# Gates of the dense expert mixer: added cell by cell into a zeroed DRAM table by indirect DMAs, in place of one-hot products on TensorE

## The diff under test

The one-hot stage goes (`one_hot`, `apply_gate`, `place_gates`, `turn_choice`, `choice_out`, `gates_out`). Each layer has a table `gate_table[l]` of 128x128x384 float32 in DRAM, filled with zeros earlier in the layer by 16 transfers from DRAM to DRAM. VectorE computes for every choice of a dense token the number of its cell, and GpSimd issues, for each of 3 tiles and 128 choices, one indirect DMA that adds 128 gates of 4 bytes to 128 cells: 384 per layer. They are set between the gathers of the picks, 8 or 5 behind each pick, and after every 16 GpSimd waits for all that it has issued for the tile, since two heads may choose one expert. `pace` now has 24 picks in each of the first three stages of 32 steps. The v half loads its gates from the table in blocks of 4 experts.

```diff
+def zero_gates(sp, m, l, parts):
+    sp.wait_ge(m.zeros_landed, 16 * (ZERO_WORDS // 768))
+    rows = m.gate_table[l].rearrange("(c i) j t -> c (i j t)", c=ZERO_PARTS)
+    for part in parts:
+        sp.dma_start(rows[part].rearrange("(p n) -> p n", p=P), m.zeros).then_inc(m.gates_zeroed, 16)
...
 def pace(i):
     stage, r = divmod(i, STAGE)
     if i < 0:
         return FIRST_PICKS if i == -1 else 0
-    if stage == 0:
-        return 12 + 9 * (r + 1) // 8
-    if stage in (1, 2):
-        return 48 + 16 * (stage - 1) + (r + 1) // 2
+    if stage < 3:
+        return FIRST_PICKS + 24 * stage + 3 * (r + 1) // 4
     if stage == 3:
-        return 80 + 9 * (r + 1) // 8
-    return 116 + 6 * (i - STEPS + 1) // 5
+        return 84 + 21 * (r + 1) // 16
+    return 126 + 9 * (i - STEPS + 1) // 8
...
+def scatters_after(k):
+    out = []
+    for t, each in ((0, 8), (1, 8), (2, 5)):
+        first = picks_by(STAGE * (t + 1) + 1)
+        out += [(t, c) for c in range(max(0, each * (k - first)), min(P, each * (k - first + 1)))]
+    return out
...
-    VBLOCK, ABLOCK, GBLOCK = 2, 4, 8
+    VBLOCK, ABLOCK, GBLOCK = 2, 4, 4
...
+            def add_gates(t, c):
+                pool.wait_ge(S.decoded, GATHERED + t + 1)
+                if c % ROUNDS == 0 and c > 0:
+                    pool.wait_ge(S.gates_added[t], 16 * c)
+                at = bass.IndirectOffsetOnAxis(dense_index[:, t, c:c + 1], 0)
+                pool.indirect_dma_start(gate_cells, at, dense_gate[:, t, c:c + 1], None, compute_op=ALU.add)\
+                    .then_inc(S.gates_added[t], 16)
...
+            pool.wait_ge(m.gates_zeroed, 16 * ZERO_PARTS * (l + 1))
...
             for k in range(PICKS + LAG):
                 ...
                 if k + U_ROWS < PICKS:
                     pool.wait_ge(S.dotted, k + 1)
                     u_gather(k + U_ROWS)
...
                     v_gather(p + V_ROWS)
+                for t, c in scatters_after(k):
+                    add_gates(t, c)
...
             for i in range(STEPS):
                 dots_of(i)
-                if decode_at(i - 2) is not None and decode_at(i - 2)[1] == 2:
-                    turn_choice(decode_at(i - 2)[0])
-                for n in groups_at(i - 2):
-                    place_gates(n)
...
+                if dense >= 0:
+                    c(dve.tensor_scalar(row_f, pair[:, 0], float(s.E * ND), token[:, dense:dense + 1], ALU.mult, ALU.add))
+                    c(dve.scalar_tensor_tensor(dense_index[:, dense], pair[:, 1], float(ND), row_f, ALU.mult, ALU.add))
```

More of the change, by code:

```diff
@@ L128, in build @@
         m.act_rows = nc.dram_tensor("act_rows", [s.E, P, N], F32).ap()
-        m.gate_rows = nc.dram_tensor("gate_rows", [N // STRIPE, P, s.E, STRIPE], F32).ap()
+        m.gate_table = [nc.dram_tensor(f"gate_table{l}", [s.E, P, N - GATHERED * P], F32).ap() for l in range(s.DEPTH)]
+        m.zeros = nc.dram_tensor("zeros", [P, ZERO_WORDS], F32).ap()
         m.u_blocks = nc.dram_tensor("u_blocks", [s.DEPTH, s.E, P, D], F32).ap()
@@ L137, in build @@
         m.state_out = ctx.enter_context(nc.semaphore("state_out"))
+        m.zeros_landed = ctx.enter_context(nc.semaphore("zeros_landed"))
+        m.gates_zeroed = ctx.enter_context(nc.semaphore("gates_zeroed"))
         m.early = Early([ctx.enter_context(nc.semaphore(f"early_landed{i}")) for i in range(5)])
@@ L172 @@
 ARENA = 30720
+ZERO_AT, ZERO_WORDS = ARENA - 768, 3072
+ZERO_PARTS = 16
 def setup(nc, s, m, a, early):
-    with phase(nc, "landed const silu_ready raw_ready") as (block, S):
+    zero = m.arena[:, ZERO_AT:ARENA]
+    with phase(nc, "landed const silu_ready raw_ready zeros_made") as (block, S):
         raw = m.tail[:, 0:s.KD * 2].rearrange("p (k two) -> p k two", two=2)
@@ L184, in _ @@
             early(sp)
+            sp.wait_ge(S.zeros_made, 1)
+            for i in range(ZERO_WORDS // 768):
+                sp.dma_start(m.zeros[:, i * 768:(i + 1) * 768], zero).then_inc(m.zeros_landed, 16)
             sp.wait_ge(S.landed, 32)
@@ L197, in _ @@
             c = Chain(pool, S.const)
+            pool.memset(zero, 0.0).then_inc(S.zeros_made, 1)
             c(pool.memset(m.eps[:], 1e-6))
@@ L270, in load @@
                     copy_experts(sp, m, self.a, self.layer, [self.copy_before.index(p)])
+                    zero_gates(sp, m, self.layer, [self.copy_before.index(p)])
                 if part == 0:
@@ L1197 @@
 TURNED_AT = LATE_AT
-HOT_I_AT = TURNED_AT + 2 * 1024
-U_AT, U_SLOTS = HOT_I_AT + 2 * 1024, 3
+CHOICE_AT = TURNED_AT + 2 * 1024
+U_AT, U_SLOTS = CHOICE_AT + 2 * 1024, 3
 ACT_AT, ACT_SLOTS = U_AT + 3 * 1024, 2
 TOPK = 16
-HOT = 8
-STRIPE = 16
 GATHERED = 2
@@ L1243 @@
 FIRST_PICKS = 12
[L1246 to L1252, removed]
 def head_at(i):
@@ L1301, in peer @@
     ND, N0 = DENSE * P, GATHERED * P
-    GROUPS = P // HOT
-    TG = ND // STRIPE
     PICKS, HALVES = P * GATHERED, 16 * GATHERED
@@ L1324, in peer @@
     act_out = carve(ACT_AT, ACT_SLOTS * ND).rearrange("p (b n) -> p b n", b=ACT_SLOTS)
-    hot_i = carve(HOT_I_AT, 2 * HOT * P).rearrange("p (b t n) -> p b t n", b=2, t=HOT)
-    hot_j = m.scale[:].rearrange("p b (t n) -> p b t n", t=HOT)
-    gates = carve(0, 2 * P * STRIPE).rearrange("p (b i t) -> p b i t", b=2, t=STRIPE)
+    dense_index = carve(CHOICE_AT, DENSE * P).bitcast(U32).rearrange("p (t c) -> p t c", t=DENSE)
+    dense_gate = carve(CHOICE_AT + DENSE * P, DENSE * P).rearrange("p (t c) -> p t c", t=DENSE)
     y_sum = m.shift[:]
     assert ACT_AT + ACT_SLOTS * ND <= ARENA and LATE_AT + 2 * KD * 512 <= ARENA
-    VBLOCK, ABLOCK, GBLOCK = 2, 4, 8
+    VBLOCK, ABLOCK, GBLOCK = 2, 4, 4
     V_SLOTS = 4
     v_in = [carve(at, VBLOCK * D).rearrange("p (k d) -> p k d", k=VBLOCK) for at in (0, VBLOCK * D, U_AT, TURNED_AT)]
-    g_in = carve(4096, 2 * TG * GBLOCK * STRIPE).rearrange("p (b g i t) -> p b g i t", b=2, g=TG, i=GBLOCK)
-    w_in = [carve(HOT_I_AT, ABLOCK * ND).rearrange("p (k n) -> p k n", k=ABLOCK),
+    g_in = carve(4096, 2 * GBLOCK * ND).rearrange("p (b i t) -> p b i t", b=2, i=GBLOCK)
+    w_in = [carve(CHOICE_AT, ABLOCK * ND).rearrange("p (k n) -> p k n", k=ABLOCK),
             m.scale[:].rearrange("p b d -> p (b d)")[:, 0:ABLOCK * ND].rearrange("p (k n) -> p k n", k=ABLOCK)]
-    assert 4096 + 2 * TG * GBLOCK * STRIPE <= SCORES_WORDS
+    assert 4096 + 2 * GBLOCK * ND <= SCORES_WORDS
     work = m.h[:, GATHERED:T].rearrange("p t d -> p (t d)")
@@ L1366, in peer @@
     exp_sum = take(H)
-    iota = take(P)
-    chosen = take(3 * P).rearrange("p (s t) -> p s t", s=3)
+    token = take(DENSE)
     index = m.small[:, 0:256].bitcast(U32)
@@ L1371, in peer @@
     row_f = place[:, 0:P]
-    count = row_f.bitcast(mybir.dt.int32)
+    count = place[:, 0:DENSE].bitcast(mybir.dt.int32)
     dots = m.tail[:, 0:16].rearrange("p (b j) -> p b j", b=2)
@@ L1379, in peer @@
     v_table = a.peer_v.rearrange("l e d -> (l e) d")
+    gate_cells = m.gate_table[l].rearrange("i j t -> (i j t)").unsqueeze(1)
+    ROUNDS = 16
     CHUNKS = 2 * H
@@ L1384, in peer @@
     with phase(nc, f"q_full q_out s_full s_out keys_full keys_out w_landed*2 late_landed*2 u_landed*{U_SLOTS} u_ready dots_full "
-                   f"gelu_done act_stored*{ACT_SLOTS} iota_made chain_v soft_ready exp_ready decoded choice_full "
-                   "choice_out hot_ready gated gates_full gates_out gates_stored*2 dotted gelu_ready weight_ready "
+                   f"gelu_done act_stored*{ACT_SLOTS} iota_made chain_v soft_ready exp_ready decoded gates_added*3 dotted gelu_ready weight_ready "
                    "dve_added v_landed*4 w_in_landed*2 g_landed*2 weighed tile_done") as (block, S):
@@ L1415, in _ @@
             for n in range(TILES // VBLOCK):
[L1416 to L1425, removed]
                 if n % 2 == 0:
                     w = n // 2
+                    if w == 0:
+                        for t in range(DENSE):
+                            sp.wait_ge(S.gates_added[t], 16 * P)
+                    if w >= 2:
+                        sp.wait_ge(S.weighed, GBLOCK * (w - 1))
+                    sp.dma_start(g_in[:, w % 2], m.gate_table[l][w * GBLOCK:(w + 1) * GBLOCK].rearrange("i j t -> j i t"))\
+                        .then_inc(S.g_landed[w % 2], 16)
                     if w >= 2:
@@ L1450, in v_gather @@
                 pool.indirect_dma_start(v_rows[:, p % V_ROWS], None, v_table, at).then_inc(m.v_landed[p % V_ROWS], 16)
-            pool.iota(count, pattern=[[1, P]], base=0, channel_multiplier=0).then_inc(S.iota_made, 1)
+            def add_gates(t, c):
[5 more added lines that the diff above has]
+                    .then_inc(S.gates_added[t], 16)
+            pool.iota(count, pattern=[[P, DENSE]], base=0, channel_multiplier=1).then_inc(S.iota_made, 1)
             pool.wait_ge(S.iota_made, 1)
-            pool.tensor_copy(iota, count).then_inc(S.iota_made, 1)
+            pool.tensor_copy(token, count).then_inc(S.iota_made, 1)
+            pool.wait_ge(m.gates_zeroed, 16 * ZERO_PARTS * (l + 1))
```

(42 more changed lines are left out.)

## What the kernel has to compute

```python
def peer(h, w_q, subkeys, u_tab, v_tab):
    ...
    s1, i1 = lax.top_k(s[:, :, 0], PEER_TOPK)
    s2, i2 = lax.top_k(s[:, :, 1], PEER_TOPK)
    ...
    cidx = (i1[..., :, None] * N_KEYS + i2[..., None, :]).reshape(T, PEER_HEADS, PEER_TOPK * PEER_TOPK)
    sc, pos = lax.top_k(cand, PEER_TOPK)
    eidx = jnp.take_along_axis(cidx, pos, axis=-1)
    gate = jax.nn.softmax(sc, axis=-1).astype(h.dtype)
    ...
    def expert_block(args):
        xi, ei, gi = args
        a = jax.nn.gelu(jnp.einsum('td,tkd->tk', xi, u_tab[ei]), approximate=False)
        return jnp.einsum('tk,tkd->td', gi * a, v_tab[ei])
```

## Baseline

| | us |
|---|---|
| time, median of 3 runs | 4637.03 |
| the profiled execution: its time, its span | 4627.72, 4625.9 |
| PE busy in the span | 4218.2 (91%) |
| DVE busy | 3226.3 (70%) |
| ACT busy | 938.3 (20%) |
| POOL busy | 1364.0 (29%) |
| layer 0, dots half with gates placed, 1290 to 1490: PE, DVE, ACT, POOL busy; DMA share | 193.80, 177.90, 86.46, 29.03; 0.70 |
| layer 0, first part of the dots half, 894 to 1090: the same | 180.26, 177.60, 17.22, 71.81; 0.84 |
| layer 0, v half, 1704 to 2100: the same | 374.99, 237.57, 2.30, 196.80; 1.04 |

### Profiler output for the unedited kernel

One profiled execution on the slowest core, in us unless ns is written; L12 is line 12 of the kernel. 1 busy time (PEld: TensorE's weight loads), 2 busy tenths in 40 slices (PEclk: granted clock), 3 DMA queues, 4 the chain that ended last, 5 costly groups with the idle time before them and its releaser, 6 DMA issues. The chain is left out here.

```text
span 4625.9 us, 42071 instructions
## 1 busy us (share of the span) xinstructions
PE 4218.2 (91%) x14022; PEld 2370.9 (51%) x14022; DVE 3226.3 (70%) x5792; ACT 938.3 (20%) x2042; POOL 1364.0 (29%) x1267
## 2 busy tenths in 40 slices
PE   7997789899999999999988799989999999999997
PEld 2556757555656654444434344755565665444443
DVE  3885756899988975565653454689988886655655
ACT  1212212101535430000002342210253452000000
POOL 0003600233111344544521231024211143545442
PEclk9998889999999999999998799999999999999998
DMA  6875954687767899999969663568776699999995
GB/s 207 271 248 155 274 163 84 205 307 271 255 230 252 315 371 391 387 391 386 392 246 308 202 182 87 115 206 313 267 258 229 236 342 375 391 386 391 388 390 217
DMA packets 613062, 1281.92 MB, mean 277 GB/s; under 512 B 41784, under 2 KB 356280, under 8 KB 606574
## 3 DMA queue, kind: packets, MB, share of 16 engines
q1 hardware_dynamic: 405944, 627.91, 41.1%
q0 software_dynamic: 147456, 536.94, 32.5%
q10 hardware_dynamic: 59448, 114.40, 6.5%
HBM read 1174.96 MB, written 238.36 MB: 306 GB/s over the span
## 5 line engine op out<-in xcount | busy, mean ns | idle before, releaser
L1510 PE MATMUL ps<-hT,arena 128*128 128x384 f32 x4096 | 1377.0, 495 | 101.0 <-DVE arena L1741 100.7
L1510 PEld LDWEIGHTS ps<-hT,arena 128*128 128x128 f32 x4096 | 781.0, 194 | 644.4 <-DVE arena L1741 92.4
L1450 POOL DMA_INDIRECT arena<-in_peer_v,small x512 | 546.3, 1067 | 1412.5 <-DVE mod_shift L1768 1319.6
L1446 POOL DMA_INDIRECT arena<-in_peer_u,small x512 | 594.2, 1161 | 780.0 <-DVE tail L1750 452.4
L1557 PE MATMUL ps<-arena 128*128 128x512 f32 x1536 | 691.2, 611 | 84.8 <-DMA arena<-in_peer_v 84.8
L1557 PE MATMUL ps<-arena,mod_scale 128*128 128x512 f32 x1536 | 664.4, 592 | 0.0
L1768 DVE SCALAR_TENSOR_TENSOR mod_shift<-arena,tail,mod_shift 128x1024 f32<-128x1024 f32 x508 | 651.9, 1283 | 13.0 <-DVE h L1713 1.0
L1750 DVE CUSTOM_DVE_ANT_0 arena<-arena,h 128x1024 f32<-128x1024 f32 x512 | 617.0, 1214 | 13.4 <-DMA arena<-in_peer_u,small 10.6
L1557 PEld LDWEIGHTS ps<-arena 128*128 128x128 f32 x1536 | 298.9, 196 | 475.9 <-issue 474.4
L1557 PEld LDWEIGHTS ps<-arena,mod_scale 128*128 128x128 f32 x1536 | 291.8, 190 | 367.4 <-issue 367.4
L1775 DVE TENSOR_TENSOR arena<-arena 128x384 f32<-128x384 f32 x128 | 71.3, 557 | 535.9 <-DMA arena<-act_rows 535.9
(11 more groups left out here) (286 smaller groups left out, 3984.8 us busy)
## 6 DMA issues: line engine op xcount, KB each, us to landing
u_blocks<-in_peer_u SPq DMA_DIRECT2D x128, 1024.0 KB, 13.0
arena<-u_blocks SPq DMA_DIRECT2D x256, 512.0 KB, 5.4
arena<-in_peer_v SPq DMA_DIRECT2D x128, 1024.0 KB, 12.5
act_rows<-arena ACTq DMA_DIRECT2D x256, 192.0 KB, 3.8
gate_rows<-arena ACTq DMA_DIRECT2D x48, 1024.0 KB, 6.8
arena<-gate_rows SPq DMA_DIRECT2D x32, 1536.0 KB, 40.8
arena<-in_w_mod SPq DMA_DIRECT2D x72, 512.0 KB, 6.3
arena<-in_peer_w_q SPq DMA_DIRECT2D x64, 512.0 KB, 12.0
```

What stands on the lines that cost most here:

```text
L1446: pool.indirect_dma_start(u_rows[:, p % U_ROWS], None, u_table, at).then_inc(m.u_landed[p % U_ROWS], 16)
L1450: pool.indirect_dma_start(v_rows[:, p % V_ROWS], None, v_table, at).then_inc(m.v_landed[p % V_ROWS], 16)
L1510: mm = pe.matmul(m.ps[:, i % 4, 0:ND], u_turned[:, i % 2, k], m.hT[:, k, N0:N], start=(k == 0), stop=(k == KD - 1))
```

## On the chip

New time over old: 1.1985, so slower.

The changed kernel takes 5558.97 us (median of 4 runs, 5555.08 to 5561.54) against 4635.89 us for the kernel before in the same comparison: a ratio of 1.1985, 95% interval 1.197 to 1.2001. It is slower by 923 us. The forecast was 4900 us, at most 5130.

What follows compares the result with a forecast made beforehand. GpSimd's adds and picks were to outlast TensorE's work in the dots half, making u rows late: about 250 us lost per layer against 125 gained, so 4637 + 2 x 130, about 4900 us, range 4700 to 5130.

Steps and rivals of the forecast that it cites:

- the limit moves to GpSimd: Dots half, pick 37 to 112: GpSimd needs 662 us plus some 75 us of waits, TensorE 454 us; slower, chance 0.85.
- what is removed: Per layer, gate placing and one-hots go: dots half falls to about 700 us, gaining some 105 us; v half may gain 20.
- the price of one add: Dots half, GpSimd: an add of 4-byte cells takes 1.24 us like a back-to-back gather, 384 x 1.24 = 476 us.
- 21 waits for landed rounds: Dots half, GpSimd: waits guessed at 3 to 4 us each, some 75 us.
- the 75 picks: Dots half, GpSimd between first and last scatter: 75 picks x 2.48 = 186 us.
- the slots of gathered rows: Dots half: six slots hide about 30 us for each tile, and some is lost again between tiles.
- 454 us for TensorE: Dots half, pick 37 to 112: TensorE needs only 84 steps x 5.4 = 454 us.
- the zeros: Earlier stages: filling the tables with zeros costs a few us.
- The forecast's opposite case: Scatters take GpSimd half as long, rounds land at once, about 425 us under 454, near 4400 us; faster, chance 0.13.

## Afterwards

### Why the kernel became slower, and why by more than was forecast

**The main cause.** The 768 indirect DMAs that add the gates occupy GpSimd, 2.04 us each from one to the next, and the gathers of u rows for the picks stand behind them in the same stream of instructions. Where eight adds are issued behind each pick, a pick costs GpSimd 18.5 us, 16 us of that for the adds. TensorE could go on at 7.3 us a pick (5.5 us a step without the adds, 0.75 picks a step). VectorE waits for the u row, the next u block is turned late, and TensorE stands: 943.6 us of such waits in the changed kernel, 101 us before. Without the adds the kernel took 4448.7 us in place of 5559.0: they cost 1110 us. Three memsets in the place of each add, 1.79 us together, move nothing by DMA, and with them the kernel took 5326 us. And in all five kernels that were timed with something in the adds' places (adds, adds of 64 cells, half of the adds, writes, memsets) layer 0's dots half is the stretch from the first of these instructions to the last, which GpSimd fills, plus 239 to 242 us. So occupation of the engine is the cause, and not traffic on the queue.

**The account.** The 923 us are three parts. Taking the one-hot stage away, with the new pace and the longer pieces of gates, gives 286 us (4635.9 to 4349.9 us, measured without adds and zeros). Filling the tables costs 99 us. The adds cost 1110 us.

**Right: the limit moves to GpSimd, and the kernel gets slower.** The forecast named the mechanism that the runs show: GpSimd needs more time for the picks and adds than TensorE for the same picks, six slots of u rows can't cover it, and TensorE stands.

**Right: what is removed.** The forecast had 125 us per layer, 105 of them in the dots half (down to 700 us) and 20 in the v half. Without adds the dots half takes 701 us in place of 810, and the v half 33 us less. That is 142 us per layer.

**Wrong, the step that failed: the price of one add.** The forecast took for it the 1.24 us from one gather to the next, because it has 128 addresses like a gather. In layer 0 it takes 2.00 us (2.04 with the waits for landed rounds, which the forecast counted apart). That is 384 x 0.76 = 291 us per layer, 582 us in all, most of the distance between forecast and result (659 us). Most of it is the operation: when the same 4-byte cells were written in place of added, the instruction fell from 1.69 to 1.075 us, and the kernel took 5089 us, which lies in the forecast's range. The small cells do not set it, since the write of the same cells took no longer than a gather of 4 KB rows (1.13 us in the mean in the changed kernel), and the number of addresses does so only in small part: with 64 cells in place of 128 an add still took 1.53 us. A smaller part is that 1.24 us holds for gathers when nothing disturbs them; the mean gather of the kernel before took 1.16 us, 1.46 us with the 0.30 us to the next. The Trainium skill, "DMA: Bandwidth & Descriptors", section "SWDGE vs HWDGE vs iDMA", says that descriptors of DMAs issued from GpSimd are computed there by software; the trace agrees in that the engine is busy for each of them. The same page of the Trainium skill, section "Anatomy of one DMA — SWDGE (gpsimd) path", calls the generation of descriptors small and variable, with little growth in their number. The trace agrees with the second half (0.16 us for 64 cells more); the first does not help here, where 768 adds of 1.69 us make 1297 us of busy time. Why the add operation needs 0.61 us more of GpSimd than the write was not settled.

**Smaller misses of the same sum.** The forecast gave 21 waits for landed rounds 75 us per layer. They took 18 us in layer 0, since most of a round had landed (2.9 to 6.7 us after issue) by the time the next was due. It gave the 75 picks 186 us, and they took 226 us: 31 us of that are waits until VectorE had freed a slot, and the gathers were a little slower than back to back. It let the slots of gathered rows hide about 30 us for each tile, less what is lost between tiles, 33 us in all. GpSimd's stretch of 1009 us against the forecast's 454 us for TensorE leaves 555 us, and 547 us were lost, so almost nothing was hidden. Per layer that is 291 us too little for the adds, 57 too much for the rounds, 40 too little for the picks and 24 for the slots, about 297 us, the distance from 250 us forecast to 547 us lost.

**Too small: the zeros.** "A few us" were 99 us in the two layers. In layer 0 the 16 transfers of 1.5 MB stand in the SyncE queue between the loads of the modulation weights, for which VectorE waits in that stage: 104 us with the zeros, 33 us without, while a load's median time to landing was 11.1 us with them and 6.4 us without. In layer 1 another 28 us went. There a store issued behind the 16 transfers kept SyncE waiting 65.9 us (6.0 without zeros), the load of `attn_sink` was issued only after it, and VectorE waited 41.3 us for that load (10.3 without zeros).

**Not a cause: TensorE's clock.** Where TensorE was half idle (100.17 us busy of 200) the granted clock was 0.74 in the mean, between its two levels of 1.2 and 2.4 GHz; single products took from 486 ns to 1009 ns. Over the execution the mean is 551 ns in place of 495. But VectorE waited only 50.9 us for TensorE before it turned blocks, and GpSimd, which sets the stretch, waited for no TensorE in it: the slower products fall into waits that exist anyway.

These are two stretches of the changed kernel, one in the dots half and one in the v half (start:end, us, busy PE, PEld, DVE, ACT, POOL, granted clock, DMA share, GB/s). DMA is far from its limit in the first, where u rows are waited for, at a third of the rate of the second:

```profile
1290.00:1490.00 200.00, 100.17 (x231) 54.63 (x232) 73.68 (x141) 9.85 (x18) 161.61 (x110) 0.74 0.57 134
...
2230.00:2600.00 370.00, 356.57 (x820) 156.14 (x820) 216.91 (x312) 2.09 (x10) 174.84 (x158) 0.99 1.03 402
```

**The other way out.** The forecast's opposite case was an add of half a gather's price, with no stall and 4400 us. No run had such an add, so that case is untested. With no adds at all, and zeros kept, the kernel took 4449 us; with every second add, 192 per layer, it took 4834 us and was slower than before.

### What to carry to other kernels

Before work is moved to an engine that looks 70% idle, multiply the number of its new instructions by the time from one to the next, and compare with what the stretch where they fall has left. Then look at what stands behind them in the same stream. Here 384 tiny DMAs per layer cost more than the one-hot stage that they replaced. Price an accumulating DMA by itself, since a plain one of the same shape was 0.61 us cheaper. And look at what is queued behind the fill of a table "somewhere earlier": here it cost 99 us.

### What the runs showed of the hardware that was not expected

- An indirect DMA of 128 cells of 4 bytes from SBUF to DRAM holds GpSimd 0.97 us (median) as a write and 1.56 us as an add; with 64 cells the add takes 1.41 us. About 0.30 us passes before the next starts. A gather of 128 rows of 4 KB takes 0.94 us (median before), though its pieces are 1024 times as large.
- The write took 32 packets on the queue per instruction and the add 144, the same as a gather of the kernel before (147456 packets for 1024 gathers). With 64 cells the add took 80.
- Of the first 145 adds of layer 0, 13 took over 2.05 us, up to 2.6, in place of 1.56. What lengthens these was not tried.
